# Norm boundaries of a four-block decoder trunk: squares and gains taken straight from PSUM, residual and splits moved to VectorE, two weight tiles per activation slice

## What was changed

The square of a block's output is taken by ScalarE from PSUM. VectorE then multiplies the PSUM values by the gain into `xn` after the square, and the copy `y` is gone (in boundary 2 the output bias goes into both operations). All residual sums are on VectorE, each one pair behind the scaling; GpSimd has no part in a boundary any more. VectorE also takes the rests of all 8 slices, two slices behind the scaling. The extra matmuls of `stat_x` go from 8 and 8 to 6 and 4. Two weight-tile conversions on ScalarE (`c_round`) change place in boundaries 0 and 2. The first two weight tiles after boundary 0 and after boundary 1 are multiplied together, slice by slice. The part for the second SwiGLU block worked on two tiles together already.

```diff
             pool.dma_start(ca[:], cat).then_inc(ca_in, 16)
-            pool.wait_ge(x_in, 16)
-
-            def boundary(i):
-                lo, hi = cols_c(i)
-                for m in BY_POOL:
-                    pool.wait_ge(scaled, KT * i + m + 2)
-                    pool.tensor_tensor(x[:, m:m + 2, lo:hi], x[:, m:m + 2, lo:hi], y[:, m:m + 2, lo:hi], ALU.add).then_inc(res_pool, 2)
-                if i == 3:
-                    return
-                for kt in range(1, KT, 2):
-                    pool.wait_ge(nhi_ready, KT * i + kt + 1)
-                    pool.tensor_tensor(xhl[:, kt, 1, lo:hi], xn[:, kt, lo:hi], xhl[:, kt, 0, lo:hi].bitcast(F32),
-                                       ALU.subtract).then_inc(n_odd, 1)
-
...
             def wait_n(i, kt):
-                pe.wait_ge(n_odd if kt % 2 else n_even, KT // 2 * i + kt // 2 + 1)
+                pe.wait_ge(n_split, KT * i + kt + 1)
...
             def stat_x(i, bank):
                 lo, hi = cols_c(i)
-                keep_clock(SPARE_BANK[i], 8)
-                for k, m in enumerate(RES_ORDER):
-                    pe.wait_ge(sqx_r, KT * i + 2 * k + 2)
+                keep_clock(SPARE_BANK[i], 6)
+                for m in range(0, KT, 2):
+                    pe.wait_ge(sqx_r, KT * i + m + 2)
                     for t in (m, m + 1):
                         ins = mm(banks(bank)[:, 0:hi - lo], ones, sq[:, t, lo:hi], t == 0)
                 ins.then_inc(sumx_f, 1)
-                keep_clock(SPARE_BANK[i], 8)
+                keep_clock(SPARE_BANK[i], 4)
...
-                        for up in range(2):
+                        if f == 0:
+                            pe.wait_ge(y_out, KT)
+                            for up in range(2):
+                                wait_weights(n_c + up)
+                            for kt in range(KT):
+                                wait_n(i, kt)
+                                for up in range(2):
+                                    ins = three(banks(up)[:, 0:NA], n_c + up, kt, xhl[:, kt, 0, :], xhl[:, kt, 1, :], kt == 0, False)
+                                    if kt == KT - 1:
+                                        ins.then_inc(cw_used, 1)
+                            n_c += 2
...
             pe.wait_ge(rsx_r, 2)
-            for l in range(12):
+            for l in range(2):
+                wait_weights(n_c + l)
+            for kt in range(KT):
+                wait_n(1, kt)
+                for l in range(2):
+                    ins = three(banks(l)[:, 0:NA], n_c + l, kt, xhl[:, kt, 0, :], xhl[:, kt, 1, :], kt == 0, False)
+                    if kt == KT - 1:
+                        ins.then_inc(cw_used, 1)
+            n_c += 2
+            rotate(0)
+            for l in range(2, 12):
...
+                rotate(l - 1)
...
-                for m in RES_ORDER:
+                for m in range(0, KT, 2):
                     wait_residual(act, i, m)
                     act.activation(sq[:, m:m + 2, lo:hi], x[:, m:m + 2, lo:hi], ACT.Square).then_inc(sqx_r, 2)
-                if i in NEXT:
-                    c_round(NEXT[i] + 2)
+                    if m == 0 and i in NEXT:
+                        c_round(NEXT[i] + 2)
                 act.wait_ge(sumx_f, i + 1)
                 root(rs[:, 1, lo:hi], bank_x, hi - lo, rsx_r)
-                if i in NEXT:
-                    c_round(NEXT[i] + 3)
                 for kt in range(KT):
                     act.wait_ge(n_ready, KT * i + kt + 1)
                     act.activation(xhl[:, kt, 0, lo:hi], xn[:, kt, lo:hi], ACT.Copy).then_inc(nhi_ready, 1)
-
-            def square_y(first, lo):
-
-                for m in range(0, KT, 2):
-                    act.wait_ge(y_out, first + m + 2)
-                    act.activation(sq[:, m:m + 2, lo:NA], y[:, m:m + 2, lo:NA], ACT.Square).then_inc(sqy_r, 2)
+                if i in NEXT:
+                    c_round(NEXT[i] + 3)
+
+            def square_y(m, bank, w):
+
+                act.activation(sq[:, m:m + 2, NA - w:NA], banks(bank)[:, 0:2 * w].rearrange("p (m a) -> p m a", m=2),
+                               ACT.Square).then_inc(sqy_r, 2)
...
@@ -1814,8 +1812,8 @@
             c_round(N_FFN1 + 1)
 
             for t in range(KT):
-                act.wait_ge(y_out, 2 * KT + t + 1)
-                act.activation(sq[:, t, OWN:NA], y[:, t, OWN:NA], ACT.Square).then_inc(sqy_r, 1)
+                act.wait_ge(cw_used, n + 1)
+                act.activation(sq[:, t, OWN:NA], banks(t % 4)[:, 0:OWN], ACT.Square, bias=par_col(BO + t)).then_inc(sqy_r, 1)
...
-            def y_pair(m, bank):
-
-                dve.tensor_copy(y[:, m:m + 2, :].rearrange("p a b -> p (a b)"), banks(bank)).then_inc(y_out, 2)
+            def y_pair(i, m, bank, w):
+
+                dve.wait_ge(sqy_r, KT * i + m + 2)
+                for k in range(2):
+                    dve.tensor_scalar(xn[:, m + k, NA - w:NA], banks(bank)[:, k * w:k * w + w],
+                                      par_col(G0 + KT * (2 * i + 1) + m + k), None, ALU.mult).then_inc(y_out, 1)
...
 
             def boundary(i):
                 lo, hi = cols_c(i)
-                gy, gx = G0 + KT * (2 * i + 1), G0 + KT * (2 * i + 2)
-
-                dve.wait_ge(y_out, KT * (i + 1))
-                for kt in range(KT):
-                    ins = dve.tensor_scalar(xn[:, kt, lo:hi], y[:, kt, lo:hi], par_col(gy + kt), None, ALU.mult)
-                own.link(ins)
+                gx = G0 + KT * (2 * i + 2)
+
                 if i in FIRST_SPLIT:
                     c_lo(FIRST_SPLIT[i])
                 dve.wait_ge(rsy_r, i + 1)
@@ -2110,15 +2107,20 @@
                 def factor(k):
                     return rs[:, k, lo:hi].unsqueeze(1).to_broadcast([P, 2, hi - lo])
 
+                dve.wait_ge(y_out, KT * (i + 1))
+
+                def residual(m):
+                    dve.wait_ge(scaled, KT * i + m + 2)
+                    dve.tensor_tensor(x[:, m:m + 2, lo:hi], x[:, m:m + 2, lo:hi], y[:, m:m + 2, lo:hi], ALU.add).then_inc(res_r, 2)
                 for m in range(0, KT, 2):
                     dve.tensor_tensor(y[:, m:m + 2, lo:hi], xn[:, m:m + 2, lo:hi], factor(0), ALU.mult).then_inc(scaled, 2)
-                for m in BY_DVE:
-                    dve.wait_ge(scaled, KT * i + m + 2)
-                    dve.tensor_tensor(x[:, m:m + 2, lo:hi], x[:, m:m + 2, lo:hi], y[:, m:m + 2, lo:hi], ALU.add).then_inc(res_dve, 2)
+                    if m >= 2:
+                        residual(m - 2)
+                residual(KT - 2)
                 if i == 3:
                     return
 
-                for m in BY_DVE + BY_POOL:
+                for m in range(0, KT, 2):
                     wait_residual(dve, i, m)
                     for kt in (m, m + 1):
                         ins = dve.tensor_scalar(xn[:, kt, lo:hi], x[:, kt, lo:hi], par_col(gx + kt), None, ALU.mult)
@@ -2130,17 +2132,17 @@
                 def rest(kt):
                     dve.wait_ge(nhi_ready, KT * i + kt + 1)
                     dve.tensor_tensor(xhl[:, kt, 1, lo:hi], xn[:, kt, lo:hi], xhl[:, kt, 0, lo:hi].bitcast(F32),
-                                      ALU.subtract).then_inc(n_even, 1)
+                                      ALU.subtract).then_inc(n_split, 1)
                 for kt in range(KT):
                     dve.tensor_tensor(xn[:, kt, lo:hi], xn[:, kt, lo:hi], rs[:, 1, lo:hi], ALU.mult).then_inc(n_ready, 1)
-                    if kt >= 2 and kt % 2 == 0:
+                    if kt >= 2:
                         rest(kt - 2)
                 rest(KT - 2)
+                rest(KT - 1)
 
             n = KT
             for m in range(0, KT, 2):
-                dve.wait_ge(cw_used, m + 2)
-                y_pair(m, m // 2)
+                y_pair(0, m, m // 2, NA)
             boundary(0)
             c_lo(n + 2)
             c_lo(n + 3)
@@ -2167,14 +2169,7 @@
                             c_lo(n + WBUF)
                         n += 1
                 for m in range(0, KT, 2):
-                    if m + 2 < KT:
-                        dve.wait_ge(bank_full, KT // 2 * L - L + m // 2 + 1)
-                    else:
-                        dve.wait_ge(cw_used, n)
-                    if L == 0:
-                        y_pair(m, 4 + m // 2)
-                    else:
-                        dve.tensor_copy(y[:, m:m + 2, OWN:NA], banks(4 + m // 2)[:, 0:NA].rearrange("p (m a) -> p m a", m=2)).then_inc(y_out, 2)
+                    y_pair(2 * L + 1, m, 4 + m // 2, w)
 
             ffn(0)
             boundary(1)
@@ -2239,9 +2234,9 @@
             c_lo(N_FFN1)
             c_lo(N_FFN1 + 1)
             for t in range(KT):
-                dve.wait_ge(cw_used, n + 1)
+                dve.wait_ge(sqy_r, 2 * KT + t + 1)
                 o = banks(t % 4)
-                dve.tensor_scalar(y[:, t, OWN:NA], o[:, 0:OWN], par_col(BO + t), None, ALU.add).then_inc(y_out, 1)
```

(53 more changed lines are left out.)

## The computation

```python
def rmsnorm(x, g):
    xf = x.astype(jnp.float32)
    y = xf * lax.rsqrt(jnp.mean(xf * xf, axis=-1, keepdims=True) + RMS_EPS)
    return (y * g.astype(jnp.float32)).astype(x.dtype)

def swiglu_ffn(x, w_gate_up, w_down):
    h = x @ w_gate_up
    gate, up = h[..., :D_FF], h[..., D_FF:]
    return (jax.nn.silu(gate) * up) @ w_down
...
    for i in range(DEPTH):
...
        x = x + rmsnorm(h, norm_g[i, 1])
        h = swiglu_ffn(rmsnorm(x, norm_g[i, 2]), ffn_w_gate_up[i], ffn_w_down[i])
        x = x + rmsnorm(h, norm_g[i, 3])
    return x
```

## Baseline

| what | value |
|---|---|
| time, median of 3 runs | 1137.92 us (1137.41 to 1141.14) |
| profiled execution, its own time | 1142.38 us |
| span of its slowest core (core 2) | 1140.6 us |
| spans of the 8 cores | 1125.1 to 1140.6 us |
| PE, PEld, DVE, ACT, POOL busy | 88%, 76%, 57%, 48%, 25% |
| chain that ended last, by engine | PE 66%, issue 14%, DVE 7%, POOL 6%, ACT 6%, DMA 1% |

### Its profile

One profiled execution on the slowest core, in us unless ns is written; L12 is line 12 of the kernel. 1 busy time (PEld: TensorE's weight loads), 2 busy tenths in 40 slices (PEclk: granted clock), 3 DMA queues, 4 the chain that ended last, 5 costly groups with the idle time before them and its releaser, 6 DMA issues.

```text
span 1140.6 us, 33246 instructions; the slowest of 8 cores (1125.1 to 1140.6 us)
## 1 busy us (share of the span) xinstructions
PE 999.3 (88%) x14546; PEld 861.8 (76%) x14546; DVE 647.9 (57%) x999; ACT 548.5 (48%) x1044; POOL 287.8 (25%) x297
## 2 busy tenths in 40 slices
PE   4999999999577888777877779899999989799997
PEld 2847777877466666666666668799999989599997
DVE  3781214032467877787875553865565674656554
ACT  3134335222276777766765460544444443445553
POOL 0000111022345445545453321322232221210000
PEclk8999999999689999999998889999999999899999
DMA  8413443510301102113114033255655633357991
GB/s 261 146 59 114 163 161 134 178 71 38 103 29 52 62 20 78 50 32 77 41 41 138 25 95 109 67 175 187 185 182 182 189 128 114 108 186 251 330 328 70
DMA packets 45039, 141.41 MB, mean 124 GB/s; under 512 B 4768, under 2 KB 6944, under 8 KB 44896
## 3 DMA queue, kind: packets, MB, share of 16 engines
q1 hardware_dynamic: 39360, 119.29, 32.8%
q0 software_dynamic: 5392, 19.89, 4.5%
q10 hardware_dynamic: 144, 0.11, 0.0%
HBM read 121.97 MB, written 17.30 MB: 122 GB/s over the span
## 4 chain that ended last, share of the span: by engine, by line
PE 66%; issue 14%; DVE 7%; POOL 6%; ACT 6%; DMA 1%; DVEq 0%; POOLq 0%; ACTq 0%
PE ps L778 63%; POOL SP L727 3%; PE ps L939 2%; DVE Wc L1976 1%; DMA h<-xT 1%; POOL XT L721 1%; POOL Kc L717 1%; DVE y L2114 1%; DVE xn L2135 1%; ACT XT L1562 1%; ACT XT L1565 1%; POOL T L696 1%; DVE X L1972 1%; DVE T L2024 1%; ACT T L1626 0%
## 5 line engine op out<-in xcount | busy, mean ns | idle before, releaser
L1665 ACT ACTIVATE cwh<-ring 128x1024 fp32r<-128x1024 f32 x108 | 112.3, 1055 | 106.3 <-PE ps L778 106.2
L778 PE MATMUL ps<-xhl,cwh 128*128 128x256 f32 x768 | 143.1, 287 | 2.6 <-POOL xhl L755 1.4
L2073 DVE TENSOR_TENSOR cwl<-ring,cwh 128x1024 fp32r<-128x1024 f32 x86 | 104.5, 1232 | 57.2 <-ACT cwh L1665 54.2
L778 PEld LDWEIGHTS ps<-xhl,cwh 128*128 128x128 f32 x768 | 121.1, 194 | 5.0 <-DVE xhl L2132 2.4
L778 PE MATMUL ps<-xhl,cwl 128*128 128x256 f32 x384 | 109.4, 285 | 0.0
L727 POOL TENSOR_SCALAR SP<-S,pend 128x64 f32<-128x64 f32 x112 | 61.5, 549 | 118.9 <-DVE S L1989 100.9
L1837 DVE TENSOR_TENSOR wl<-wst,wh 128x1024 fp32r<-128x1024 f32 x16 | 21.8, 1359 | 117.8 <-ACT wh L1448 114.9
L762 POOL TENSOR_TENSOR cwl<-ring,cwh 128x1024 fp32r<-128x1024 f32 x22 | 52.9, 2405 | 128.6 <-ACT cwh L1665 128.6
L778 PE MATMUL ps<-xh,wh 128*128 128x512 f32 x256 | 81.9, 401 | 0.0
L778 PE MATMUL ps<-xl,wh 128*128 128x512 f32 x256 | 79.4, 391 | 0.0
L778 PE MATMUL ps<-xh,wl 128*128 128x512 f32 x256 | 79.0, 390 | 0.0
(11 more groups left out here) (265 smaller groups left out, 2353.2 us busy)
## 6 DMA issues: line engine op xcount, KB each, us to landing
ring<-wt SPq DMA_DIRECT2D x134, 512.0 KB, 4.9
wst<-wt SPq DMA_DIRECT2D x26, 512.0 KB, 3.6
craw<-wt SPq DMA_DIRECT2D x26, 512.0 KB, 6.1
kv_scratch<-ost POOLq DMA_DIRECT2D x16, 512.0 KB, 2.9
wa_scratch<-ost POOLq DMA_DIRECT2D x16, 512.0 KB, 2.9
T<-wa_scratch SPq DMA_DIRECT2D x16, 256.0 KB, 4.1
vin<-kv_scratch SPq DMA_DIRECT2D x16, 256.0 KB, 3.1
T_b<-wa_scratch SPq DMA_DIRECT2D x16, 256.0 KB, 3.1
```

The costliest lines, as they stand in the source:

```text
L778: return pe.matmul(o, a, b, start=start, stop=stop, skip_group_check=True)
L1665: act.activation(c_hi_tile(n), loaded_tile(n), ACT.Copy).then_inc(cw_hi, 1)
L2073: dve.tensor_tensor(c_lo_tile(n), loaded_tile(n), c_hi_tile(n).bitcast(F32), ALU.subtract).then_inc(cw_lo, 1)
```

## On the chip

Run time went down by 1.2%.

The kernel after took 1127.74 us (median of six runs, 1121.94 to 1145.28), the kernel before 1137.72 us (median of six, 1136.92 to 1141.14). In one of the six runs after, one die was disturbed; the comparison leaves that run out and gives a ratio of 0.9879 with a 95% interval of 0.9855 to 0.9902. Applied to 1137.72 us that is 1124.0 us, a gain of 13.8 us (11.2 to 16.5). The plain medians lie closer together, 10.0 us apart. The profiled execution after took 1127.4 us, and its slowest core, core 2 again, spans 1125.6 us; the eight cores span 1110.9 to 1125.6 us.

The account below looks back on a forecast made before the run. At the boundaries no engine is full; a chain of ScalarE, VectorE, GpSimd and TensorE steps sets the time. Boundaries 0 to 3 give about 5.8, about 4.7, 0.6 and 0, sum 11 us; forecast 1127.5 us, range 1124 to 1132.

Parts of the forecast that it names:

- The end: Boundary 3: gains nothing, as VectorE alone is no faster than VectorE and GpSimd together.
- the splits: Sixteen VectorE operations at 0.36 to 0.42 us make about 6.3 us, hardly less than the 6.7 us before.
- the pairing: Two weight tiles per slice during the splits: the second tile, 24 matmuls or 2.9 us, is hidden.
- a weight conversion: Boundary 0: converting a weight tile on VectorE takes back 0.8 us of the residual's gain.
- The clock: Boundary 0: TensorE stood at 1.2 GHz right after its last wait; denser work should avoid that, 1.5 us more.
- boundary 2: Gains 0.6 us: two tiles were together before, and the next wait is for VectorE's weight split.
- The squares from PSUM: Boundaries 0 and 1: sums over `y` run at TensorE's pace once one square is there; 0 and 0.5 us.
- The residual: Eight VectorE operations alone take about 5.2 us, squares following; the second sum ends some 1.9 us earlier.
- a waiting rotation: Boundary 1: a rotation that now waits for its input loses 0.7 us, leaving a gain of about 4.7 us.
- The feared slowdown: Thinner filler matmuls let TensorE fall to 1.2 GHz in boundaries 0 and 1, with splits over 0.42 us: 1143 us.

## Review

### Why the kernel became faster, and where the prediction was wrong

The prediction was 1127.5 us, a gain of 10.4 us, in a range of 1124 to 1132 us. The direction and most mechanisms held, the size did not: the ratio of 0.9879 makes 13.8 us, or 1124.0 us, at the lower edge of the range and just outside it, and the forecast gain lies below the measured interval of 11.2 to 16.5 us. Read from the first root of a core to its end, the change is worth 14.5 us on the mean of the eight cores, where the prediction's own sum is 11 us; the forecast took off only 10.4 us and gives no reason for the difference. (Boundary 0 is the norm and residual stretch before the first SwiGLU block, 1 the one before attention, 2 the one before the second SwiGLU block; the end is the last one. The first root of a boundary belongs to the norm of the block's output, the second to the norm of the new `x`.)

**The step that failed.** Two steps were off by about 1 us each, and two by about half of that. The end was put at nothing and brought 1.0 us on every core. Behind the second root of boundary 0 the splits and the pairing, less what a weight conversion takes back, were to bring 2.5 us and brought 3.6 us on cores at full clock: the splits were said to gain hardly anything, and they became 2.2 us shorter. The clock was put at 1.5 us and is worth 2.1 us on the mean of the cores, and boundary 2 at 0.6 us and brought 1.15 us. Each is told below.

**The main cause.** The largest part of the gain comes from taking the residual sums off GpSimd. Put on VectorE alone in the kernel before, they shortened every core by 7.0 us on average behind the first root; with half put back on GpSimd in the kernel after, it was 7.0 us longer, where the whole change is worth 14.5 us. Three effects make this up. First, four scalings of 128 x 512 took 4.64 us beside GpSimd's sums, while alone an operation of this size takes 0.69 us and the next starts 0.6 us later, so that the second sum ends 1.8 us earlier in boundaries 0 and 1 each. The page "SBUF — State Buffer" of the Trainium skill (section "SBUF: two separate sides") calls the ports that the two engines share "an exclusive lock, not a bandwidth split", which holds for a VectorE operation with two inputs in SBUF beside a GpSimd operation that reads SBUF. The trace agrees: the two scalings that started ahead of GpSimd's sums took 0.69 us each, and the two that started while one ran 1.75 us each, in all 48 cases with such sums. No run separates these waits from GpSimd's own sums, which at 1.6 us each are slower than VectorE's 0.69 us. Second, while it waited for those sums, TensorE stood idle for 0.8 us and again for 1.7 us (1.65 and 1.7 us with the thinner filling), and its clock fell in this stretch in 21 of 48 cases (three kernels with GpSimd in the residual, two long boundaries, eight cores). With the residual on VectorE it fell in none of 80. A drop lengthened the stretch by 1.4 to 2.6 us. Third, the end: see below.

**The squares from PSUM** were to bring nothing in boundary 0 and 0.5 us in boundary 1. The stage that ends with the first root of boundary 1 went from 176.40 to 175.76 us, 0.65 us; in boundary 0 the time from the block's last matmul to the root was 3.49 us before and after, as the sum still ran at TensorE's pace. Right.

**The residual** was to end the second sum 1.9 us earlier. It was 1.8 us. Right, but the prediction took back 0.8 us in boundary 0 for a weight conversion on VectorE that in the trace held the next step up by only some 0.15 us (it ended at 725.81, the root at 725.58).

**The splits** were to take 6.3 us for sixteen VectorE operations, from their durations of 0.36 to 0.42 us, against 6.7 us before, so that hardly anything was gained. They took 5.45 us: the operations last 0.42 us but start 0.335 us apart, and start to start is what counts. The 6.7 us were those of boundary 1; in boundary 0 scalings and splits had taken 7.7 us on every core. So 0.4 us was counted where they became 2.2 and 1.2 us shorter. The pairing was then to hide a second tile of 2.9 us. Splits on VectorE alone feed TensorE a slice every 0.67 us, and two tiles need 0.72 us of it, so that pairing gives less: undone in the kernel after, boundaries 0 and 1 took only 1.5 and 1.0 us more. In boundary 1 the two errors cancelled by luck (2.6 us counted behind the second root, 2.5 measured; the 0.7 us that a waiting rotation was to take back was not measured by itself). In boundary 0 they did not. With the odd splits put back on GpSimd in the kernel after it was only 0.9 and 0.15 us more, since the paired tiles hide a part.

**The clock** was counted once, with 1.5 us, for the drop that the slowest core showed in its splits in boundary 0. On that core this is what it cost (36.2 us for the boundary, 34.7 us at full clock). But in the kernel before, drops in that place are seen on four of eight cores, and others ahead of the second root, on two cores in boundary 0 and on four in boundary 1, for which the prediction had no term. Over eight cores boundary 0 went from 35.8 to 29.3 us and boundary 1 from 25.8 to 20.5 us; on cores without a drop from 34.7 and 24.8. So 1.1 and 0.9 us of the mean gain are drops that no longer come. With the residual on VectorE alone TensorE was busy for 3.73 and 3.85 of 4 us and stayed at 2.4 GHz, and on a core that dropped it had been busy for 2.35 and 2.30 of 4 us and was then at 1.2 GHz, a granted clock of 0.51. The page "TensorE: Matmul & The Clock Gate" of the Trainium skill (Part 1) says that "the default state is throttled, and activity releases the throttle", and these windows agree with it. The same idle gaps brought no drop in 27 of the 48 cases, so the gaps alone do not decide it; what else does stays open.

**The end** was to gain nothing, as VectorE alone is no faster than the two engines together, although the prediction had counted 1.9 us for the same work in the long boundaries. From the last root to the end it went from 7.1 to 6.1 us on every core. On the slowest core the time from the first scaling to the last residual fell from 3.16 to 2.77 us. The rest is in the four stores. SyncE needed 0.40 to 0.50 us to issue one, and before they went out in the order of pairs 0, 4, 2, 6, where pair 2 (ready at 1136.5) stood behind pair 4 (1137.1) and pair 6 (1137.4) behind both, so that SyncE was done 1.1 us after the last sum; in the order of completion it was 0.6 us. With half of the residual and the old order back the end took 7.0 us again. No run changed the order of the stores alone.

**Boundary 2** was put at 0.6 us. It brought 1.15 us: 0.55 us from its first root to its second, which is the residual, and 0.6 us from there to the third Silu, where the residual alone brought nothing. Of the latter, 0.2 us went again with the odd splits put back on GpSimd; the rest was not taken apart. The weight split still ends the last wait, but VectorE reaches it sooner.

**The feared slowdown**, thinner filler matmuls that let the clock fall, did not come. With 8 and 8 instead of 6 and 4 the clock held too, and boundaries 0 and 1 grew by 0.5 and 0.6 us, a gain for which the prediction had no term. This holds with the residual on VectorE. With half of it on GpSimd the clock fell in 10 of 16 cases with the thin filling and in 11 of 32 with the thick one; whether that is more than chance was not tested.

Open is what share of the scatter of whole times (1121.94 to 1129.71 us in five of the six runs after) comes from the stages ahead of the first boundary: the first root starts between 702.6 and 716.5 us on the eight cores, and no run here was made to explain that.

### What to carry to other kernels

Sharing short elementwise work between VectorE and GpSimd can be slower than VectorE alone: add up VectorE's operations by their distance from start to start, and compare with the stretched ones in the trace. Where TensorE waits in a chain of small steps, look at the granted clock on all cores and not only on the slowest one, since the same gaps cost nothing on one core and 1.4 to 2.6 us on another. Read a length in the boundary for which it is used: the splits took 7.7 us in one and 6.65 us in the next. Issue stores in the order in which their data is finished.

### What the runs showed of the hardware that was not expected

- TensorE's clock fell in 11 of 32 cases with idle gaps of 0.8 and 1.7 us, one soon after the other, and in 10 of 16 with gaps of 1.65 and 1.7 us; it fell in none of 48 with a gap of 1.13 us, followed by 0.34 us or by none, and in none of 32 with 0.27 us. Where it fell, the last twelve matmuls of a sum took up to 5.49 us and not 2.86 us.
- A VectorE scaling of 128 x 512 that started while a GpSimd sum of the same size (1.6 us) ran took 1.75 us in 96 of 96 cases, and one that started ahead of it 0.69 us in 96 of 96.
- VectorE's operations on 128 x 256 fp32 with two inputs last 0.42 us and start 0.335 us apart, those on 128 x 512 last 0.69 us and start 0.60 us apart.
- The multiplication by the gain takes 0.40 us a slice of 256 when it reads PSUM (eight in 3.23 us) and 0.27 us when it reads SBUF (eight in 2.19 us). It lies behind the sum and cost nothing here.
